# One decoder layer on one core: a second adaLN tile shared between VectorE and TensorE, and a finer spread of filler matmuls through the score and logit loops

### Which function is being tuned?

```python
mod = silu(c) @ w_ada + b_ada                       # 1024 x 6144
shift_m, scale_m, gate_m, shift_f, scale_f, gate_f = split(mod, 6)
h = rms_norm(x, norm_mix_w) * (1 + scale_m) + shift_m
z = h @ w_in                                        # 21 column blocks
y_a = hgrn2_branch(qa, fa, ia, ga, ...) @ w_proj_a  # gated recurrence, 4 heads
y_b = dsa_branch(qb, kb, vb, iq, ik, iw, ...) @ w_proj_b
#   score = sum_h iw * relu(iq_h . ik); the 64 best keys of a token are kept
#   logits = q_h . k / 8 + bias; softmax over the kept keys; times v
x = x + gate_m * ((sigmoid(g_a) * y_a + sigmoid(g_b) * y_b) @ w_out)
h = rms_norm(x, norm_ffn_w) * (1 + scale_f) + shift_f
x = x + gate_f * moe(h)                             # top 4 of 32 experts, float32 weights
out = rms_norm(x, final_norm_w)
```

### Which lines change?

Three things change. Tile 7 of `w_ada` joins tile 6 in `SHARED_ADA`: VectorE takes one row of it instead of two, and TensorE makes the products of the other row with eight more one-column matmuls, in the same PSUM accumulation, before it sums `acc` of the second vector; the slot of tile 7 is free again when both have read it. The twelve matmuls of z block 3 that stood as four after each of units 1, 3 and 5 of the score loop now stand as one or two after each of the eight units, and the same is done with block 7 in the logit loop. ScalarE evicts z block 9 before its six copies of transposed probabilities instead of after them.

```diff
-        SHARED_ADA = (6,)
+        SHARED_ADA = (6, 7)
...
             evac_z(8)
+            evac_z(9)
             a.wait_ge(brow_out, 16)
             for u in range(6):
                 a.wait_ge(pT_mm, u + 1)
                 nc.scalar.activation(pT[:, u // 2, 4 * (u % 2):4 * (u % 2) + 4, :],
                                      ps[:, 2 + u % 2, :].rearrange("p (h t) -> p h t", h=4),
                                      ACT.Copy).then_inc(pT_ready, 1)
-            evac_z(9)
...
                 last.then_inc(score_mm, 1)
-                if u in (1, 3, 5):
-                    z_part(3, 2 * u + 2, 2 * u + 6)
+                z_part(3, 4 + 3 * u // 2, 4 + 3 * (u + 1) // 2)
...
                 last.then_inc(logit_mm, 1)
-                if u in (1, 3, 5):
-                    z_part(7, 2 * u + 2, 2 * u + 6)
+                z_part(7, 4 + 3 * u // 2, 4 + 3 * (u + 1) // 2)
```

### What does the profiler show before the change?

How to read it: one execution, slowest core, us unless ns; L and a number is a source line. 1 busy time by engine, 2 the same in 40 slices (tenths; PEclk the granted TensorE clock), 3 DMA queues, 4 the chain that set the end, 5 groups by cost and what they waited for, 6 DMA issues and landing times.

```text
span 1223.8 us, 14356 instructions
## 1 busy us (share of the span) xinstructions
PE 1119.4 (91%) x5709; PEld 572.6 (47%) x5709; DVE 394.1 (32%) x831; ACT 194.4 (16%) x417; POOL 14.5 (1%) x27
## 2 busy tenths in 40 slices
PE   7999999999999897989898989898898989898996
PEld 4888899887334242424242433324242424242432
DVE  6477984434603030303030312213030303030523
ACT  4115323002111010202020111101010101020102
POOL 0110000000000000000000000000000000000000
PEclk9999999999999999999998999999999999999998
DMA  9995752796999999999999999999999999999995
GB/s 360 341 337 173 248 172 82 263 405 240 422 395 416 426 430 430 432 431 430 432 431 430 430 432 430 431 432 431 430 431 433 429 431 433 431 429 431 427 423 228
DMA packets 71066, 467.05 MB, mean 382 GB/s; under 512 B 8532, under 2 KB 33416, under 8 KB 45560
## 3 DMA queue, kind: packets, MB, share of 16 engines
q1 hardware_dynamic: 68384, 460.11, 91.1%
q0 software_dynamic: 1616, 6.23, 1.4%
q10 hardware_dynamic: 1032, 0.23, 0.1%
HBM read 463.93 MB, written 2.62 MB: 381 GB/s over the span
## 4 chain that ended last, share of the span: by engine, by line
PE 68%; DMA 26%; DVE 4%; issue 1%; SPq 1%; ACT 0%; DVEq 0%; POOL 0%; ACTq 0%; POOLq 0%
DMA raw_b<-in_w_mlp_dram 23%; PE ps L1924 21%; PE ps L1946 17%; PE ps L1625 7%; PE ps L1904 4%; PE ps L1896 3%; PE ps L1956 3%; PE ps L1789 2%; PE ps L1799 2%; DMA raw_ring<-in_w_mlp_dram 2%; PE ps L1648 1%; PE ps L1742 1%; DVE acc L939 1%; PE ps L1579 1%; PE ps L1621 1%
## 5 line engine op out<-in xcount | busy, mean ns | idle before, releaser
L1924 PE MATMUL ps<-raw_b,xs 128*64 128x512 f32 x1216 | 339.4, 611 | 55.1 <-DMA raw_b<-in_w_mlp_dram 31.8
L1924 PE MATMUL ps<-raw_ring,xs 128*64 128x512 f32 x784 | 248.0, 622 | 23.7 <-DMA raw_ring<-in_w_mlp_dram 23.7
L1924 PEld LDWEIGHTS ps<-raw_b,xs 128*64 128x64 f32 x1216 | 111.2, 141 | 272.0 <-issue 239.9
L1946 PE MATMUL ps<-raw_ring,hidden_work 128*64 128x512 f32 x752 | 219.7, 595 | 1.8 <-DMA raw_ring<-in_w_mlp_dram 1.1
L1402 DVE COPY hs_lin<-ps 128x512 f32<-128x512 f32 x16 | 11.1, 692 | 532.0 <-PE ps L1924 532.0
L1924 PEld LDWEIGHTS ps<-raw_ring,xs 128*64 128x64 f32 x784 | 75.9, 143 | 107.0 <-issue 73.7
L1946 PE MATMUL ps<-raw_b,hidden_work 128*64 128x512 f32 x272 | 113.4, 596 | 0.0
L1946 PEld LDWEIGHTS ps<-raw_ring,hidden_work 128*64 128x64 f32 x752 | 67.3, 137 | 72.2 <-issue 70.3
L1625 PE MATMUL ps<-hT,raw_ring 128*128 128x256 f32 x416 | 91.5, 379 | 0.0
L843 ACT ACTIVATE h<-ps 128x512 f32<-128x512 f32 x16 | 9.6, 597 | 479.4 <-PE ps L1924 479.4
L1625 PEld LDWEIGHTS ps<-hT,raw_ring 128*128 128x128 f32 x416 | 78.5, 190 | 11.1 <-issue 0.8
(11 more groups left out here) (318 smaller groups left out, 875.6 us busy)
## 6 DMA issues: line engine op xcount, KB each, us to landing
raw_b<-in_w_mlp_dram SPq DMA_DIRECT2D x88, 2048.0 KB, 17.0
raw_ring<-in_w_mlp_dram SPq DMA_DIRECT2D x87, 2048.0 KB, 17.0
raw_ring<-in_w_ada_dram SPq DMA_DIRECT2D x24, 1024.0 KB, 10.7
raw_ring<-in_w_in_dram SPq DMA_DIRECT2D x20, 1024.0 KB, 7.4
raw_ring<-in_w_mlp_dram SPq DMA_DIRECT2D x14, 1024.0 KB, 13.6
raw_b<-in_w_mlp_dram SPq DMA_DIRECT2D x6, 1024.0 KB, 12.4
raw_ring<-in_w_out_dram SPq DMA_DIRECT2D x4, 1024.0 KB, 8.8
extra_tile<-in_w_mlp_dram SPq DMA_DIRECT2D x2, 2048.0 KB, 12.8
```

Of the source, the lines that this page charges most:

```text
L1924: last = mm(ps[64 * ab:64 * ab + 64, nb, :], xs[:, 2 * i + j, SLOTS * ab:SLOTS * ab + SLOTS], expert_slot(slot_of(g, i, ab))[:, 2 * FF * j ...
L1946: last = mm(ps[64 * ab:64 * ab + 64, 4 + nb, :], act[:, 4 * i + j, SLOTS * ab:SLOTS * ab + SLOTS], expert_slot(slot_of(g, W1_TILES + i, ab ...
```

### How long did it take before?

| | |
|---|---|
| time, median of 3 runs | 1225.57 us (1224.76 to 1227.74) |
| profiled execution, own time | 1225.57 us |
| its span | 1223.8 us |
| mean granted TensorE clock | 0.981 of full |
| TensorE matmul busy | 1119.4 us (91%) |
| TensorE weight load busy | 572.6 us (47%) |
| VectorE busy | 394.1 us (32%) |
| ScalarE busy | 194.4 us (16%) |
| HBM traffic | 467.05 MB, mean 382 GB/s |
| chain that ended last | PE 68%, DMA 26%, DVE 4% |

### Did it help?

The edit cost 0.57% of the run time.

The kernel with the change takes 1233.46 us (median of 5, 1232.19 to 1233.92) against 1226.09 us (median of 5, 1224.76 to 1227.83): a ratio of 1.0057, 95% interval [1.0044, 1.007]. It is about 7 us slower, more than the forecast range allowed.

The account below looks back on a forecast made before the run. Mixer bound by TensorE, then VectorE, then TensorE; expert stretch by DMA. VectorE's 3.4 + 1.0 - 1.4 = +3.0 us and TensorE's +3.1, less perhaps 0.3 to 0.5 in loads, gave 1228.3 us; range 1225.3 to 1231.0.

Parts of the forecast that it names:

- TensorE's order of work binds up to 104 us, then VectorE, and a shift of the mixer reaches the end nearly whole: Mixer: TensorE's order binds to about 104 us, VectorE to 145.8, then TensorE; DMA-bound expert loads pass a shift on nearly whole.
- forecast loss of 0.3 to 0.5 us in loads: Expert stretch: about 0.3 to 0.5 us of the mixer's delay may be lost in loads that arrive unchanged.
- Tile 7 costs 3.4 us at the front, and VectorE's saving is worth nothing: Front: eight more matmuls ahead of hT and z block 0 add about 3.4 us; VectorE's spared 1.3 us gains nothing.
- Units handed over earlier give VectorE 1.4 us: Logit loop: three of twelve fillers move behind the start of unit 6, handing VectorE its chain about 1.4 us earlier.
- Parting neighbouring units costs about 0.5 us in each loop: Score and logit loops: breaking the overlap of neighbouring units on opposite partition halves may cost about 0.5 us in each.
- The sum on TensorE's side: To the first level: 3.4 + 1.0 less the 1.33 us TensorE waited there, giving +3.1 us.
- On VectorE's side: VectorE's sum: 3.4 for the front, plus 1.0 for both loops, less 1.4 for earlier units, giving +3.0 us.
- ScalarE's earlier eviction delays the copies a little, off the chain: Z block 9: evicting it earlier only pushes ScalarE's copies back by a few tenths of a us, off the chain.
- The strongest way past the bound is a broken overlap of 1 us or more in each loop, 1230.5 us: Both loops: lost overlap costs 1 us or more each, giving about 1230.5 us, slower; slower overall had chance 0.35.

### Why the prediction missed

The cause, first. Most of the loss comes from the finer spread of the filler matmuls: with it alone the kernel took 1231.86 us against 1225.71 (ratio 1.0052), and with tile 7 alone 1227.57 us (1.0016). In the kernel before, two units of the score and logit loops followed each other directly, each contracting over 64 partitions, one over the lower half and one over the upper, and TensorE ran them at the same time. The change puts a filler that uses all 128 partitions between every two of them. A unit of 256 columns alone then takes 1.06 us, as long as the pair before (1.07), and one of 128 columns 0.64 us, as long as its pair (0.65). Each loop grew from 11.0 or 11.2 us to 15.3 us. About 2.5 us of these 4.1 or 4.2 are the lost overlap. The other 1.6 are alternation: TensorE goes between groups over 64 and over 128 partitions more often, and each such step costs about 0.2 us.

That this is overlap, and not alternation alone, is shown by a run that left all fillers and waits in place and only reordered the units so that neighbours lay on the same half: a pair went from 1.07 to 1.92 us and from 0.65 to 1.08 us, each loop grew by 2.5 us, and the kernel took 1229.71 us (1.0034). The Trainium skill, TensorE: Matmul & The Clock Gate, Part 3 on packing small matmuls, says that small contractions placed in different row groups run concurrently. This case's trace agrees: 16 instructions of 402 ns each are busy for 2.4 us in the kernel before and for 4.5 us once fillers part them.

Point by point:

- Forecast: TensorE's order of work binds up to 104 us, then VectorE, and a shift of the mixer reaches the end nearly whole. Right in the main; at 58.6 us TensorE also waited 0.35 us for a load. From the first recurrence level to the end of the span it was 1077.98 us before and 1077.2 after; so the span grew by 8.3 us, the 9.1 us that the first level is late less 0.8 us. The forecast loss of 0.3 to 0.5 us in loads is not shown: in all four experiments this stretch took 1076.5 to 1076.8 us, also where the first level was not late (146.00 us), so the 0.8 us can be scatter.
- Forecast: Tile 7 costs 3.4 us at the front, and VectorE's saving is worth nothing. Right in kind, a little too large. The first z block started 3.3 us later (38.83 against 35.53), but z block 3 only 2.45 us later: the first z block ran 0.5 us shorter, and TensorE no longer waited 0.35 us for block 3's load. The kernel with tile 7 shared and nothing else changed took 1.9 us more (interval 0.6 to 3.2). Kernels with the same front differ by up to 1.3 us in when they reach z block 3, so the size is not known closer than that.
- Forecast: Units handed over earlier give VectorE 1.4 us. Right in kind, and a little too small. TensorE leaves the logit loop 10.6 us later than before, and VectorE is done with the logits only 8.7 us later (114.38 against 105.66), so 1.9 us came of it. A run that put three fillers after every second unit, and so left the pairs whole, had VectorE 1.5 us earlier, counted from z block 3, with loops of 11.2 and 11.65 us; it took 1224.74 us, a gain that its interval does not show (ratio 0.9992, 0.9984 to 1.0001).
- Forecast: Parting neighbouring units costs about 0.5 us in each loop. This is the step that failed. The mechanism was named, but its size was taken as half a microsecond without being worked out; it was 4.1 and 4.2 us, 8.3 us in all where the sum had 1.0. The rows at hand already spoke against it: eight unit instructions in 1.23 us, 0.15 us each, against 0.25 us for a filler of the same columns. At the fillers' rate the sixteen of 256 columns in a loop alone would have cost 16 x 0.10 = 1.6 us more. Not priced either were the 128-column units (about 0.9 us a loop) and the four added alternations, about 0.4 us each.
- The sum on TensorE's side closes with the measured terms put in: 2.45 + 4.1 + 4.2 - 0.2 for the blocks between the loops = 10.6 us, less the 1.33 us of wait at the first level, gives 9.2; measured 9.1. On VectorE's side, 10.6 - 1.9 = 8.7 us is no check, since the 1.9 is itself the difference of the two. VectorE set the first level before; in the kernel after TensorE arrives there without a wait that the view shows.
- Forecast: ScalarE's earlier eviction delays the copies a little, off the chain. Right in the result and not in the reason. With and without it, the stretch from z block 3 to the first level took 93.47 us; but the copies are on the chain once the fillers are spread (TensorE waits 0.40 and 0.29 us for them), and the eviction did not push them back, since it ran while TensorE made the first transposes.
- Forecast: The strongest way past the bound is a broken overlap of 1 us or more in each loop, 1230.5 us. The right direction and cause, at a quarter of the size. The figure does not follow from its condition either: 1 us in each loop gives 1229.2 to 1229.6 us by the forecast's own sum, and 1230.5 us would need about 1.5 us in each.

### What carries over to other kernels?

Before placing filler matmuls between small ones, look at which partitions the small ones contract over. Neighbours on opposite halves, whose group has a busy time well under count times mean length, are a unit of work of their own: put fillers between pairs and not inside one. And when a term of a sum rests on a suspected overlap, price it in full from the rows (count times the difference of the rates), with each added alternation beside it.

### What was not expected of the hardware?

- Two units (four instructions each, over 64 partitions) on opposite halves that follow each other directly take as long as one alone: 0.65 against 0.64 us at 128 columns, 1.07 against 1.06 us at 256. Same-half neighbours take 1.08 and 1.92 us, 0.2 us less than two lone units: a group of units has a fixed part of 0.2 us, whether it holds four instructions or eight.
- A group of fillers behind a unit has one too: two instructions take 0.63 us, four 1.06, six 1.49 and eight 1.92, so 0.215 us for each instruction and 0.2 us for the group. Eight that follow another block over 128 partitions take 1.73 us, so the fixed part belongs to the step between 64 and 128 partitions.
- Nothing stood idle meanwhile: TensorE counts as busy all through both loops, before and after, so its busy share hid that the units' cost had about doubled.
